# Cached value rows finished inside the shared up projection, residual rows re-timed, row sums gated on one table

## The chip, the cores and the metric

The kernel is one program that runs on all 8 cores of a Trainium2 chip, each core with its own share of the tokens. The metric is the device time of the slowest core in microseconds (us). A core has TensorE for matmuls (PE, its weight loads PEld), VectorE (DVE), ScalarE (ACT), GpSimd (POOL) and SyncE (SP), which here only issues transfers. All queues of a core share 16 DMA engines. A load of weights is issued by POOL and converts float32 in HBM to bf16 in SBUF on its way.

## The reference, cut to what matters

```python
def decoder_layer(x, ssm_state, ssm_conv_state, ffn_conv_state, p):
    h = rms_norm(x, p["norm_mix_pre"])
    proj = h @ p["w_in"]                                   # gate u | gate v | SSD z | x,B,C | dt
    gate_out, chunk_v = chunk_spatial_gate(a_u, a_v, ...)  # chunk_v: layer-normed v, also an output
    ssm_out, new_ssm, new_ssm_conv = ssd_mixer(z, xbc, dt_raw, ssm_state, ...)
    mix = jnp.concatenate([gate_out, ssm_out], axis=-1) @ p["w_out"]
    x = x + rms_norm(mix, p["norm_mix_post"])
    f, new_ffn_conv = conv_ffn(rms_norm(x, p["norm_ffn_pre"]), ffn_conv_state, ...)
    x = x + rms_norm(f, p["norm_ffn_post"])
    return x, new_ssm, new_ssm_conv, new_ffn_conv, chunk_v

def chunk_spatial_gate(a_u, a_v, ln_g, ln_b, w_s, b_s):
    u = jax.nn.gelu(a_u, approximate=False)
    v = layer_norm(jax.nn.gelu(a_v, approximate=False), ln_g, ln_b)
    s = jnp.einsum("hts,bnshd->bnthd", tril(w_s), v) + b_s
    return u * s, v[:, start:]                             # the second value is the cached value rows
```

The width is 2048, the FFN width 5632. Each core has 1024 prompt tokens and 128 sample tokens. Outputs are the new rows, the states and the cached value rows of the last chunk (`chunk_v`), for prompt and sample.

## The kernel before, in words

**Stages.** A core goes through a list of stages: a light pass over the preceding tokens (L1, L2), then for two token groups A (512 columns) and B (642 columns: prompt and sample) the stages x, z, s (the state-space part), g (the gate) and w (the output projection). Then follows one shared up projection (`up`) for both groups and the down projections dA and dB. Within an engine the order is the order of the program. Engines wait on each other's semaphores only.

**Weights.** There are four weight slots. POOL issues every weight load (line 2136), in the order of use, and each waits until PE is done with the block four places earlier. So POOL is always just three blocks ahead of PE, and all that blocks POOL delays the loads behind it. In `up` there are 18 blocks for A alone (t = 0 to 17), then 26 for A and B together (t = 18 to 43; the names AB or shared blocks are used below) and 18 for B alone. In dA each output tile takes two blocks of 22 matmuls.

**Banks.** In `up`, PE rotates over 6 PSUM banks. An A part takes 2 and a B part 4, so one shared block uses all six once, and a bank is used again one block later. DVE frees a bank with the taps of the convolution (lines 1962 to 1980). `mult` (line 1983) then multiplies the two halves and writes the activation tile `actT`.

**Residual rows of B.** After the output projection the rows of B stand in `mo["B"]`. POOL adds the residual (`pool_x1`, line 2190) from eight `xr` buffers that SP loads (line 2462), then DVE and ACT form the second norm, DVE writes `h2["B"]` (line 1932), and SP stores `mo["B"]` to an internal tensor `x1d["B"]` (line 2469): the first eight as soon as their additions are done, the rest after `h2["B"]`. The memory of `mo["B"]` is taken over by `actT["B"]` and by the state buffers `SJ`, so `mult` of the blocks 18 and 19 of B and POOL's first state load (line 2292) wait for these stores. DVE also needs `fcv`, the cached convolution rows, at the first B block; SP loads it between the `xr` loads (line 2459).

**States.** From t = 18 on, POOL loads one half state per block (line 2295) and scales it one block later (line 2302), PE makes its product, DVE adds it, ACT stores it.

**Cached value rows.** In gate B ACT writes the normalised v to `cvx` in HBM. They still need the scale and shift of the layer norm. SP does this after the last up block in four rounds r (line 2477 on): load four tiles `cvs`, wait for POOL, store two tiles, and wait for those stores before the next round. POOL does `pool_cv` (lines 2317 and 2319) in stage dA, after the weight loads of the output tiles f = 1, 4, 7, 10.

**Final rows.** For y of A, SP loads x1 tiles and stores results (lines 2489 and 2493) around POOL's additions in dB. After them it loads the 16 tiles of x1 of B (12 to 15 at line 2498, and 0 to 11, which lie on `fo["A"]`, at line 2501), all needed by the final additions.

**The gate's row sums.** `rows()` in `pe_gate` multiplies the masked spatial weights with ones. DVE makes the masked tables in four steps for B (`wsl` 0 and 1: prompt; 2 and 3: sample), then normalises three tiles of v, then forms `Q` from the row sums (line 1821).

Of the kernel before, what the change touches and what calls it, by code (L numbers as in the profile page):

```python
# [104 lines left out]
def emit(nc, tables, strict):  # L105
# [88 lines left out]
    def fit(gaps, *tiles):  # L194
# [3 lines left out]
        for (name, shape, dt) in tiles:  # L198
# [9 lines left out]
            else:  # L208
# [76 lines left out]
    cvs = place(32.25, "cvs", [128, 4, 512])  # L285
# [7 lines left out]
                "xr": [place(63.5 + 2.5625 * i, "xr", [128, 642]) for i in range(8)]}}  # L293
# [25 lines left out]
    xr_in = [sig("xr_in%d" % i) for i in range(8)]  # L319
    x1_out = sig("x1_out")  # L320
    x1b_out = [sig("x1b_out%d" % i) for i in range(2)]
    y_out = sig("y_out")
    x1b_in = sig("x1b_in")
# [414 lines left out]
    def pe_gate(pe, g):  # L738
# [13 lines left out]
        def rows():  # L752

            pe.wait_ge(dq.h, dq.of("ws", g))
# [1197 lines left out]
    def dve_up(v):  # L1952
# [231 lines left out]

    def pool_x1(pl, g, f):
        r = CH[g]["xr"]
        s = f % len(r)
# [117 lines left out]
    def pool_up(pl):  # L2305
        for t in range(len(UP_BLOCKS)):
# [4 lines left out]
            pool_state(pl, t)  # L2311

# [26 lines left out]
    def gpsimd_prog(pl):  # L2339
# [5 lines left out]
        for n, st in enumerate(STAGES):  # L2345
# [49 lines left out]
    def sync_prog(s):  # L2395
# [60 lines left out]
        s.wait_ge(mm.h, mm.of("mo", "B", 15, 1))  # L2456
        for f in range(16):
            if f == 8:
                s.dma_start(out=fcv[:, :, :], in_=fconvT[:, :, :]).then_inc(aux_in.h, aux_in.dma("fconv"))
            if f >= 8:  # L2460
                s.wait_ge(po.h, po.of("x1", "B", f - 8))
            s.dma_start(out=CH["B"]["xr"][f % 8][:, :], in_=xres["B"][f, :, :]
                        ).then_inc(xr_in[f % 8].h, xr_in[f % 8].dma("x1", "B", f))
        for f in range(16):
            if f < 8:
                s.wait_ge(po.h, po.of("x1", "B", f + 8))
            else:
                s.wait_ge(dq.h, dq.of("h2", "B", 15))
            s.dma_start(out=x1d["B"][f, :, :], in_=mo["B"][:, f, :]).then_inc(x1b_out[f // 8].h, x1b_out[f // 8].dma("all"))
        s.wait_ge(de.h, de.of("fconv", "B", UP_TAIL[-1], 1, 1))  # L2470
        s.dma_start(out=o_fconv_p[:, :, :], in_=hist_f[:, :, :]).then_inc(misc_out.h, misc_out.dma("fconv"))
        s.dma_start(out=o_fconv_s[:, :, :], in_=fcv[:, :, :]).then_inc(misc_out.h, misc_out.dma("fconv"))
        s.wait_ge(cvx_out.h, cvx_out.of("all"))
        s.wait_ge(mm.h, mm.of("up", "B", UP_TAIL[-1], 1, 1))
        for r in range(4):
# [6 lines left out]
            for x in range(2):  # L2482
                s.dma_start(out=o_cv["ps"[x]][:, r, :], in_=cvs[:, x, :]).then_inc(cv_out.h, cv_out.dma(r))
        s.wait_ge(misc_out.h, misc_out.of("fconv"))
        for f in range(20):
# [5 lines left out]
            if f >= 4:  # L2491
                s.wait_ge(po.h, po.of("y", "A", f - 4))
                s.dma_start(out=yT["A"][f - 4, :, :], in_=fo["A"][:, f - 4, :]).then_inc(y_out.h, y_out.dma("A", f - 4))
        s.wait_ge(cv_out.h, cv_out.of(3))
        for o in x1b_out:
            s.wait_ge(o.h, o.of("all"))
        for f in (12, 13, 14, 15):
            s.dma_start(out=FI["B"]["x1"][f][:, :], in_=x1d["B"][f, :, :]).then_inc(x1b_in.h, x1b_in.dma("all"))
        s.wait_ge(y_out.h, y_out.of("A", 15))
        for f in range(12):  # L2500
# [178 lines left out]
```

## Time and profile before

| | us |
|---|---|
| median of 3 runs | 2592.44 (2590.5 to 2722.25) |
| the profiled execution | 2577.72 |
| span of its slowest core (core 6) | 2576.1 |
| spans of all cores | 2560.9 to 2576.1 |

Busy in the span: PE 2307.2 us (90%), DVE 1377.6, ACT 853.2, POOL 679.6. The profiled execution is 14.7 us shorter than the median of the runs, so the rows below are to be set against 2577.7, and what they give is then carried over to the median. A busy share is a mean over many stages: what matters is where PE stands still and which engine or transfer released it. Rows of the timeline give the start and the length of a run of instructions, and in brackets the idle time before it with what ended it.

### The profile page before, as it was taken

The numbers are of one execution on the slowest core, as the hardware profiler recorded it, in microseconds if no ns is written. First come the engines' busy times: TensorE is split into PE (matmuls) and PEld (weight loads), VectorE is DVE, ScalarE is ACT, GpSimd is POOL, SyncE is SP. The second block draws the span as 40 slices with busy tenths as digits, with TensorE's granted clock in tenths as the row PEclk, the third lists the DMA queues.
The fourth block names the chain that finished last, engine by engine and source line by source line (L and its number), as shares of the span: only waits on it lengthen the run. The fifth ranks groups of instructions, "written<-read, shape, count | busy, mean of one in ns | idle before, by whom it ended". The sixth has DMA issues, their size and how long they took to land.

```text
span 2576.1 us, 44434 instructions; the slowest of 8 cores (2560.9 to 2576.1 us)
## 1 busy us (share of the span) xinstructions
PE 2307.2 (90%) x15805; PEld 1482.0 (58%) x15905; DVE 1377.6 (53%) x2851; ACT 853.2 (33%) x1494; POOL 679.6 (26%) x733
## 2 busy tenths in 40 slices
PE   3888899988998899877999979999999999879995
PEld 1467787547545565555667435555555675335773
DVE  3667433774335835873321587888888974000113
ACT  2656542542225534452121333333333332101110
POOL 0336531550002723540200230111111301120223
PEclk9999898998999999998999989999999999989997
DMA  8666585326985873249867998555555987878998
GB/s 208 119 149 115 104 159 99 66 46 140 191 154 122 192 141 67 52 95 189 159 128 151 193 191 156 124 131 131 131 131 132 208 156 142 169 145 154 169 185 184
DMA packets 82440, 365.73 MB, mean 142 GB/s; under 512 B 9264, under 2 KB 17712, under 8 KB 57648
## 3 DMA queue, kind: packets, MB, share of 16 engines
q0 software_dynamic: 43056, 266.49, 58.4%
q1 hardware_dynamic: 34560, 79.62, 10.9%
q10 hardware_dynamic: 4608, 16.78, 1.8%
q8 instruction: 131, 2.15, 0.3%
q14 instruction: 85, 0.70, 0.1%
HBM read 569.47 MB, written 43.07 MB: 238 GB/s over the span
## 4 chain that ended last, share of the span: by engine, by line
PE 68%; DVE 10%; DMA 9%; issue 6%; ACT 3%; POOL 2%; POOLq 1%; SPq 0%; DVEq 0%; ACTq 0%
PE psum L903 24%; PE psum L847 10%; PE psum L926 9%; PE psum L479 7%; PE psum L562 5%; PE psum L785 4%; PE psum L609 3%; DMA t_cvs<-lnrep 3%; DMA o_cv_s<-t_cvs 1%; DMA t_wslot<-w_up 1%; DMA t_wv<-wsTs 1%; DVE t_caccb L1559 1%; DMA t_xst<-xl 1%; DMA t_wslot<-w_down 1%; DMA t_sjb<-sstT 1%
## 5 line engine op out<-in xcount | busy, mean ns | idle before, releaser
L903 PE MATMUL psum<-t_h,t_wslot 128*128 128x512 bf16 (+2 forms) x4209 | 699.6, 327 | 7.6 <-DMA t_wslot<-w_up 6.0
L903 PEld LDWEIGHTS psum<-t_h,t_wslot 128*128 128x128 bf16 x4224 | 410.6, 97 | 296.4 <-issue 15.5
L926 PE MATMUL psum<-t_actT,t_wslot 128*128 128x321 bf16 (+1 forms) x1936 | 331.9, 334 | 27.7 <-DMA t_wslot<-w_down 25.7
L1405 ACT ACTIVATE t_fa<-psum,t_cpk 128x510 f32<-128x510 f32 (+2 forms) x264 | 176.2, 670 | 432.5 <-PE psum L903 351.4
L926 PEld LDWEIGHTS psum<-t_actT,t_wslot 128*128 128x128 bf16 x1936 | 190.2, 98 | 169.7 <-issue 43.4
L847 PE MATMUL psum<-t_mix,t_wslot 128*128 128x321 bf16 (+1 forms) x1525 | 256.3, 330 | 5.7 <-ACT t_accw L1354 3.1
L2027 DVE TENSOR_TENSOR t_accf<-t_accf,t_sqf 128x510 f32<-128x510 f32 (+2 forms) x32 | 27.5, 859 | 350.1 <-ACT t_sqf L1433 350.1
L847 PEld LDWEIGHTS psum<-t_mix,t_wslot 128*128 128x128 bf16 x1536 | 151.0, 98 | 109.7 <-issue 7.5
L1962 DVE SCALAR_TENSOR_TENSOR t_fa<-psum,t_cpk,t_fa 128x510 f32<-128x510 f32 (+2 forms) x264 | 150.6, 570 | 112.8 <-ACT t_fa L1405 111.3
L2146 POOL TENSOR_TENSOR t_cacc<-t_cacc,t_caccb 128x512 f32<-128x512 f32 (+2 forms) x88 | 116.6, 1326 | 237.9 <-DVE t_caccb L1559 142.3
L2136 POOL DMA_DIRECT2D t_wslot<-w_up x62 | 35.1, 566 | 504.8 <-PE psum L903 471.8
L1973 DVE SCALAR_TENSOR_TENSOR t_fa<-psum,t_cpk,t_fa 128x510 f32<-128x510 f32 (+2 forms) x264 | 150.3, 569 | 18.7 <-DVE t_fa L1962 0.5
L479 PE MATMUL psum<-t_hL,t_wslot 128*128 128x258 bf16 (+2 forms) x951 | 151.5, 318 | 0.8 <-issue 0.4
L1559 DVE SCALAR_TENSOR_TENSOR t_cacc<-psum,t_cpk,t_cacc 128x512 f32<-128x512 f32 (+2 forms) x88 | 65.8, 748 | 151.3 <-ACT t_caccb L1109 111.8
L1429 ACT COPY t_fo<-psum 128x321 f32<-128x321 f32 (+1 forms) x48 | 23.0, 479 | 348.3 <-PE psum L926 318.4
L479 PE MATMUL psum<-t_hB,t_wslot 128*128 128x322 bf16 (+1 forms) x768 | 111.3, 304 | 17.2 <-DVE t_sconv L1577 17.1
L479 PEld LDWEIGHTS psum<-t_hL,t_wslot 128*128 128x128 bf16 x960 | 94.9, 101 | 46.2 <-issue 5.1
L1104 ACT ACTIVATE t_cacc<-psum,t_cpk 128x512 f32<-128x512 f32 (+2 forms) x88 | 70.8, 805 | 139.5 <-PE psum L479 139.5
L479 PEld LDWEIGHTS psum<-t_hB,t_wslot 128*128 128x128 bf16 x768 | 74.4, 98 | 54.5 <-issue 23.6
L2136 POOL DMA_DIRECT2D t_wslot<-w_down x64 | 34.4, 538 | 270.2 <-PE psum L926 213.8
L479 PE MATMUL psum<-t_hA,t_wslot 128*128 128x259 bf16 (+1 forms) x768 | 89.1, 279 | 2.9 <-DVE t_caccb L1559 2.9
L1892 DVE TENSOR_TENSOR t_accw<-t_accw,t_sqw 128x512 f32<-128x512 f32 (+1 forms) x30 | 22.8, 759 | 127.6 <-ACT t_sqw L1354 127.5
(307 smaller groups left out, 3570.3 us busy)
## 6 DMA issues: line engine op xcount, KB each, us to landing
t_wslot<-w_in POOLq DMA_DIRECT2D x76, 1024.0 KB, 9.8
t_wslot<-w_up POOLq DMA_DIRECT2D x62, 1024.0 KB, 9.8
t_wslot<-w_down POOLq DMA_DIRECT2D x64, 704.0 KB, 12.1
t_wslot<-w_out POOLq DMA_DIRECT2D x32, 1024.0 KB, 12.5
t_wslot<-w_v POOLq DMA_DIRECT2D x16, 1024.0 KB, 9.9
t_sj<-sstT POOLq DMA_DIRECT2D x32, 512.0 KB, 10.4
o_sst_s<-t_sj ACTq DMA_DIRECT2D x32, 512.0 KB, 6.8
t_xst<-xl SPq DMA_DIRECT2D x16, 512.0 KB, 15.5
```

The costliest lines, as they stand in the source:

```text
L479: o = pe.matmul(psf[:, r0:r0 + n], W[:, (half * 16 + k) * 128:(half * 16 + k + 1) * 128], H[g][:, k, c0:c0 + n], start=(k == 0), stop=(k = ...
L562: o = pe.matmul(bk[:, 0:n], W[:, kk * 128:(kk + 1) * 128], H[g][:, k, c0:c0 + n], start=(k == 0), stop=(k == 15))
L609: o = pe.matmul(bk, h[:, k, c0:c0 + 128], W[:, (k % 8) * 512:(k % 8 + 1) * 512], start=(k == 0), stop=(k == 15))
L785: o = pe.matmul(bk[:, 0:n], W[:, kk * 128:(kk + 1) * 128], H[g][:, k, c0:c0 + n], start=(k == 0), stop=(k == 15))
L847: o = pe.matmul(bk[:, 0:n], W[:, k * 128:(k + 1) * 128], mix[g][:, k, c0:c0 + n], start=(i == 0), stop=(i == 31))
L903: o = pe.matmul(bk[:, 0:n], W[:, kk * 128:(kk + 1) * 128], h[:, k, c0:c0 + n], start=(k == 0), stop=(k == 15))
L926: o = pe.matmul(bk[ck][:, 0:n], W[:, k * 128:(k + 1) * 128], actT[g][:, kk, c0:c0 + n], start=(kk == 0), stop=(kk == 43))
L1405: a.activation(fa[q][z][:, o0:o0 + w], pb("fconv", g, c, z, ck)[:, 2:2 + w], AF.Identity, bias=fcw[:, ch, 3:4], scale=fcw[:, ch, 2:3]).the ...
L1559: o = v.scalar_tensor_tensor(out, src, w(3 - d), out, MUL, ADD)
L1962: v.scalar_tensor_tensor(out, bk[:, 1:1 + npr], w(1), out, MUL, ADD).then_inc(dq.h, dq.ev())
L1973: o = v.scalar_tensor_tensor(out, bk[:, 0:npr], w(0), out, MUL, ADD)
L2146: pl.tensor_tensor(cacc[u % 3][:, o:npr], cacc[u % 3][:, o:npr], caccb[g][u % 2][:, o:npr], ADD).then_inc(po.h, po.ev("conv", g, c))
```

## The change

1. **Cached value rows.** `cvs` moves from offset 32.25 KB to 96.5 KB, the place of the tiles 3 to 6 of `mo["B"]`. SP starts the four rounds when the stores of the tiles 0 to 6 of `x1d["B"]` have landed. POOL does the rounds in `up`, after its state work of t = 24, 28, 32 and 36, and none in dA. `mult` of the first B-only block waits for the last store of the rounds.
2. **Stores and loads of B's residual rows.** There are twelve `xr` buffers instead of eight. The first four, on the memory of `x1A`, are loaded before the end of the output projection of B. `fcv` is loaded after all sixteen. The stores of `x1d["B"]` all come after `h2["B"]`, tiles 7 to 15 first. `mult` of block 18 waits for these nine, POOL's first state load for the other seven.
3. **Loads of the final rows.** Tiles 12, 13 and 14 of B are loaded at the start of dA, 15 and 0 to 5 among the loads and stores of y of A, and only 6 to 11 after them.
4. **Row sums.** `rows()` waits for the prompt's half of the masks (`wsl` 1), and the wait for all of them is in the first `spatial`.

```diff
-    cvs = place(32.25, "cvs", [128, 4, 512])
+    cvs = place(96.5, "cvs", [128, 4, 512])
...
-                "xr": [place(63.5 + 2.5625 * i, "xr", [128, 642]) for i in range(8)]}}
+                "xr": [place(139.75 + 2.5625 * i, "xr", [128, 642]) for i in range(4)]
+                + [place(63.5 + 2.5625 * i, "xr", [128, 642]) for i in range(8)]}}
...
         def rows():
-            pe.wait_ge(dq.h, dq.of("ws", g))
+            pe.wait_ge(dq.h, dq.of("wsl", g, 1))
...
         def spatial(h):
             if h == 0:
                 pe.wait_ge(de.h, de.of("Q", g, 15))
+                pe.wait_ge(dq.h, dq.of("ws", g))
...
         def mult(c, g, u):
-            if g == "B" and c in (UP_A, UP_A + 1):
-                v.wait_ge(x1b_out[c - UP_A].h, x1b_out[c - UP_A].of("all"))
+            if (c, g) == (UP_A, "B"):
+                v.wait_ge(x1b_out[0].h, x1b_out[0].of("all"))
+            if (c, g) == (UP_TAIL[0], "B"):
+                v.wait_ge(cv_out.h, cv_out.of(3))
...
             if m == 0:
-                pl.wait_ge(x1b_out[0].h, x1b_out[0].of("all"))
+                pl.wait_ge(x1b_out[1].h, x1b_out[1].of("all"))
...
             pool_state(pl, t)
+            if t in CV_T:
+                pool_cv(pl, CV_T.index(t))
+    CV_T = (24, 28, 32, 36)
...
-                    if g == "A" and f % 3 == 1 and f < 12:
-                        pool_cv(pl, f // 3)
...
-        s.wait_ge(mm.h, mm.of("mo", "B", 15, 1))
         for f in range(16):
-            if f == 8:
-                s.dma_start(out=fcv[:, :, :], in_=fconvT[:, :, :]).then_inc(aux_in.h, aux_in.dma("fconv"))
-            if f >= 8:
+            k = xr_slot("B", f)
+            if f == 4:
+                s.wait_ge(mm.h, mm.of("mo", "B", 15, 1))
+            if f >= 12:
                 s.wait_ge(po.h, po.of("x1", "B", f - 8))
...
+        s.dma_start(out=fcv[:, :, :], in_=fconvT[:, :, :]).then_inc(aux_in.h, aux_in.dma("fconv"))
+        s.wait_ge(dq.h, dq.of("h2", "B", 15))
+        for f in list(range(7, 16)) + list(range(7)):
+            o = x1b_out[0 if f >= 7 else 1]
+            s.dma_start(out=x1d["B"][f, :, :], in_=mo["B"][:, f, :]).then_inc(o.h, o.dma("all"))
         s.wait_ge(cvx_out.h, cvx_out.of("all"))
-        s.wait_ge(mm.h, mm.of("up", "B", UP_TAIL[-1], 1, 1))
+        s.wait_ge(x1b_out[1].h, x1b_out[1].of("all"))
         for r in range(4):
...
+        s.wait_ge(mm.h, mm.of("up", "B", UP_TAIL[-1], 1, 1))
+        for f in (12, 13, 14):
+            s.dma_start(out=FI["B"]["x1"][f][:, :], in_=x1d["B"][f, :, :]).then_inc(x1b_in.h, x1b_in.dma("all"))
...
+            if f == 4:
+                s.dma_start(out=FI["B"]["x1"][15][:, :], in_=x1d["B"][15, :, :]).then_inc(x1b_in.h, x1b_in.dma("all"))
+            if f == 15:
+                s.wait_ge(ya_out[0].h, ya_out[0].of("all"))
+            if 15 <= f < 18:
+                for k in (2 * f - 30, 2 * f - 29):
+                    s.dma_start(out=FI["B"]["x1"][k][:, :], in_=x1d["B"][k, :, :]).then_inc(x1b_in.h, x1b_in.dma("all"))
+        s.wait_ge(ya_out[1].h, ya_out[1].of("all"))
+        for f in range(6, 12):
             s.dma_start(out=FI["B"]["x1"][f][:, :], in_=x1d["B"][f, :, :]).then_inc(x1b_in.h, x1b_in.dma("all"))
```

## Rows read from the trace of the kernel before

**Rows 1.** Page, part 4: the chain that ended last, by engine.
```profile
PE 68%; DVE 10%; DMA 9%; issue 6%; ACT 3%; POOL 2%; POOLq 1%; SPq 0%; DVEq 0%; ACTq 0%
```

**Rows 2.** Waits of PE from 1420 us on: total, times, longest.
```profile
PE psum L926 <- DMA t_wslot<-w_down: 25.7, 4, 8.2
PE psum L882 <- DVE t_accw L1911: 11.2, 1, 11.2
PE psum L903 <- DMA t_wslot<-w_up: 6.0, 3, 3.8
...
PE psum L946 <- DMA t_wslot<-w_down: 5.5, 2, 3.0
```

**Rows 3.** Windows: PE, PEld, DVE, ACT, POOL busy (count), granted clock, DMA share, GB/s.
```profile
1592.00:1983.00 391.00, 389.69 (x2349) 230.24 (x2373) 319.87 (x689) 126.07 (x195) 74.03 (x74) 1.00 0.57 132
...
2196.00:2229.80 33.80, 33.80 (x156) 14.99 (x154) 4.20 (x3) 3.25 (x6) 8.66 (x9) 1.00 0.76 147
...
2275.00:2290.00 15.00, 15.00 (x57) 6.22 (x58) 0.69 (x1) 1.08 (x2) 1.05 (x2) 0.81 1.01 162
```

**Rows 4.** Timeline of PE in stage dA: start, length, line, count, idle before.
```profile
2179.02 50.77 PE L926 MATMUL psum<-t_actT,t_wslot 128*128 128x510 bf16 x220 [3.05 <-DMA t_wslot<-w_down]
2236.39 30.35 PE L926 MATMUL psum<-t_actT,t_wslot 128*128 128x510 bf16 x132 [6.59 <-DMA t_wslot<-w_down]
2274.96 31.52 PE L926 MATMUL psum<-t_actT,t_wslot 128*128 128x510 bf16 x132 [8.23 <-DMA t_wslot<-w_down]
...
2314.32 30.91 PE L926 MATMUL psum<-t_actT,t_wslot 128*128 128x510 bf16 x132 [7.84 <-DMA t_wslot<-w_down]
```

**Rows 5.** Timeline of POOL in stage dA, around the second round and before.
```profile
2168.88 1.05 POOL L2136 DMA_DIRECT2D t_wslot<-w_down  x2 [11.86 <-issue]
...
2221.52 2.34 POOL L2317 TENSOR_TENSOR t_cvs<-t_cvs 128x1024 f32<-128x1024 f32 x1 [9.74 <-DMA t_cvs<-lnrep]
...
2226.57 1.65 POOL L2136 DMA_DIRECT2D t_wslot<-w_down  x3
```

**Rows 6.** Chain of waits, two weight loads in dA and at the end.
```profile
2304.25 9.94 DMA t_wslot<-w_down
...
2516.78 12.58 DMA t_wslot<-w_down
```

**Rows 7.** Transfers in the window from 2500 to 2550 us: count, size, median landing.
```profile
t_x1r<-x_B SPq DMA_DIRECT2D x12, 321.0 KB, 21.6
t_wslot<-w_down POOLq DMA_DIRECT2D x3, 704.0 KB, 13.9
```

**Rows 8.** Timeline of DVE in a shared block, the same operation twice.
```profile
1604.91 0.24 DVE L1969 SCALAR_TENSOR_TENSOR t_fa<-t_fcv,t_cpk,t_fa 128x16 f32<-128x16 f32 x1
...
1609.29 2.19 DVE L1969 SCALAR_TENSOR_TENSOR t_fa<-t_fcv,t_cpk,t_fa 128x16 f32<-128x16 f32 x1
```

**Rows 9.** Timelines of SP and DVE at the first shared blocks.
```profile
1582.43 6.72 SPq L2469 DMA_DIRECT2D x_B<-t_mo  x8
...
1598.22 0.82 DVE L1993 TENSOR_TENSOR t_actT<-t_fa 128x642 bf16<-128x642 f32 x1
```

**Rows 10.** Transfers of B's rows: stores from 1575 us, loads from 2460 us.
```profile
x_B<-t_mo SPq DMA_DIRECT2D x8, 321.0 KB, 9.9
...
t_x1r<-x_B SPq DMA_DIRECT2D x4, 321.0 KB, 30.1
```

**Rows 11.** Timeline of PE in the first blocks of the up projection.
```profile
1456.34 55.69 PE L903 MATMUL psum<-t_h,t_wslot 128*128 128x512 bf16 x251 [1.06 <-DMA t_wslot<-w_up]
```

**Rows 12.** Timelines of DVE and PE in gate B.
```profile
1172.43 1.23 DVE L1810 TENSOR_TENSOR t_wsTp<-t_wv,t_cpk 128x1024 bf16<-128x1024 f32 x1 [2.97 <-DMA t_wv<-wsTp]
...
1186.98 4.21 DVE L1821 SCALAR_TENSOR_TENSOR t_Q<-psum,t_cpk,t_Q 128x128 f32<-128x128 f32 x16
...
1185.15 1.01 PE L760 MATMUL psum<-t_wsTp,t_onesb 128*128 128x128 bf16 x8 [10.91 <-DVE t_wsTs L1810]
1188.24 0.58 PE L760 MATMUL psum<-t_wsTp,t_onesb 128*128 128x128 bf16 x4 [2.08 <-DVE t_Q L1821]
```

More of the change, by code:

```diff
@@ L318, in emit @@
     q_in = sig("q_in")
-    xr_in = [sig("xr_in%d" % i) for i in range(8)]
+    xr_in = [sig("xr_in%d" % i) for i in range(12)]
     x1_out = sig("x1_out")
@@ L322, in emit @@
     y_out = sig("y_out")
+    ya_out = [sig("ya_out%d" % i) for i in range(2)]
     x1b_in = sig("x1b_in")
@@ L2183, in pool_lite, with xr_slot @@
             pl.tensor_scalar(St[:, :], St[:, :], flg[:, 0:1], None, MUL).then_inc(po.h, po.ev("Stf"))
+    def xr_slot(g, f):
+        return f % 4 if g == "A" else (f if f < 12 else f - 8)
     def pool_x1(pl, g, f):
         r = CH[g]["xr"]
-        s = f % len(r)
+        s = xr_slot(g, f)
         pl.wait_ge(dq.h, dq.of("xn", g, f))
@@ L2455, in sync_prog @@
         s.wait_ge(dq.h, dq.of("h2", "A", 15))
-        s.wait_ge(mm.h, mm.of("mo", "B", 15, 1))
         for f in range(16):
-            if f == 8:
-                s.dma_start(out=fcv[:, :, :], in_=fconvT[:, :, :]).then_inc(aux_in.h, aux_in.dma("fconv"))
-            if f >= 8:
+            k = xr_slot("B", f)
+            if f == 4:
+                s.wait_ge(mm.h, mm.of("mo", "B", 15, 1))
+            if f >= 12:
                 s.wait_ge(po.h, po.of("x1", "B", f - 8))
[L2462 to L2472, printed above, removed]
+            s.dma_start(out=CH["B"]["xr"][k][:, :], in_=xres["B"][f, :, :]).then_inc(xr_in[k].h, xr_in[k].dma("x1", "B", f))
+        s.dma_start(out=fcv[:, :, :], in_=fconvT[:, :, :]).then_inc(aux_in.h, aux_in.dma("fconv"))
[3 more added lines that the diff above has]
+            s.dma_start(out=x1d["B"][f, :, :], in_=mo["B"][:, f, :]).then_inc(o.h, o.dma("all"))
         s.wait_ge(cvx_out.h, cvx_out.of("all"))
-        s.wait_ge(mm.h, mm.of("up", "B", UP_TAIL[-1], 1, 1))
+        s.wait_ge(x1b_out[1].h, x1b_out[1].of("all"))
         for r in range(4):
@@ L2483, in sync_prog @@
                 s.dma_start(out=o_cv["ps"[x]][:, r, :], in_=cvs[:, x, :]).then_inc(cv_out.h, cv_out.dma(r))
+        s.wait_ge(de.h, de.of("fconv", "B", UP_TAIL[-1], 1, 1))
+        s.dma_start(out=o_fconv_p[:, :, :], in_=hist_f[:, :, :]).then_inc(misc_out.h, misc_out.dma("fconv"))
+        s.dma_start(out=o_fconv_s[:, :, :], in_=fcv[:, :, :]).then_inc(misc_out.h, misc_out.dma("fconv"))
         s.wait_ge(misc_out.h, misc_out.of("fconv"))
+        for o in x1b_out:
+            s.wait_ge(o.h, o.of("all"))
+        s.wait_ge(mm.h, mm.of("up", "B", UP_TAIL[-1], 1, 1))
+        for f in (12, 13, 14):
+            s.dma_start(out=FI["B"]["x1"][f][:, :], in_=x1d["B"][f, :, :]).then_inc(x1b_in.h, x1b_in.dma("all"))
         for f in range(20):
@@ L2491, in sync_prog @@
             if f >= 4:
+                o = ya_out[(f - 4) // 8]
                 s.wait_ge(po.h, po.of("y", "A", f - 4))
[L2493 to L2500, printed above, removed]
+                s.dma_start(out=yT["A"][f - 4, :, :], in_=fo["A"][:, f - 4, :]).then_inc(o.h, o.dma("all"))
+            if f == 4:
[7 more added lines that the diff above has]
+        for f in range(6, 12):
             s.dma_start(out=FI["B"]["x1"][f][:, :], in_=x1d["B"][f, :, :]).then_inc(x1b_in.h, x1b_in.dma("all"))
@@ L2508, in sync_prog @@
                 s.dma_start(out=yT["B"][f, :, c0:c0 + n], in_=fo["B"][:, f, c0:c0 + n]).then_inc(y_out.h, y_out.dma("B", f))
-        for o in (misc_out, y_out, x1_out, *x1b_out, cvx_out, cv_out, *st_out):
+        for o in (misc_out, y_out, *ya_out, x1_out, *x1b_out, cvx_out, cv_out, *st_out):
             s.wait_ge(o.h, o.n)
```

## The prediction

> **What bounds the kernel now.** I read the chain of waits first: by engine PE holds 68% of it and transfers 9% [rows 1]. So the kernel is bound by TensorE, and an edit gains only what it takes from the places where PE stands still. The waits of PE come next. From 1420 us on there are four of any size: 25.7 us for weights in dA, 11.2 us for DVE's sum of squares in `up`, 6.0 us for weights early in `up`, and 5.5 us for weights in the last tiles of dB [rows 2]. The shared blocks of `up` have none: PE is busy 389.69 of 391 us there, at full granted clock [rows 3].
>
> The reader is to see in the timeline of PE that the stalls of 6.59, 8.23 and 7.84 us in dA come at an even distance of some 39 us [rows 4], and in POOL's timeline what stands before them: POOL waits 9.74 us for `cvs`, multiplies, and then issues three weight loads back to back, because PE had freed those slots long ago [rows 5]. PE has used up its three blocks of advance and waits until the first of these has landed, for instance 9.94 us after its issue [rows 6]. The first stall, 3.05 us, is of another kind. It follows two loads issued together at 2168.88, behind 11.86 us in which POOL's trace names nothing it waited for; no `cvs` wait is involved [rows 4, 5].
>
> **Cached value rows out of dA.** The three stalls go: 6.59 + 8.23 + 7.84 = 22.7 us. The clock comes on top. After a stall, in which PE stood still, the granted clock is 0.81 over the next 15 us, a mixture of 1.2 and 2.4 GHz; without one it is 1.00, all at 2.4 GHz [rows 3]. At full clock a matmul takes 33.80 / 156 = 0.2167 us, so 132 take 28.6 us. The runs behind the three stalls took 30.35, 31.52 and 30.91 us, in sum 7.0 us more [rows 3, 4]. Will weights keep up without the waits? In the undisturbed window transfers are busy at a share of 0.76 [rows 3], so yes. I take 29.7 us, with 22.7 as the lower bound if the clock falls for another reason.
>
> The first stall stays, and may grow. SP now reaches its x1 loads right at the start of dA, seven of them instead of the first `cvs` round. Weight loads landed in 13.9 us in the median beside twelve such loads [rows 7], against 9.94 [rows 6]: a loss between 0 and 4 us. I take 2. The Trainium skill says in "DMA: Bandwidth & Descriptors", section "Queues, rings and completion order", that each DMA engine takes turns between the queues that have work, a packet at a time. By that rule alone a weight load beside a full SP queue could take up to twice its 9.94 us, which would make the loss 10 us and the sum below 22; the 13.9 us of the trace speak for a milder sharing.
>
> **The same work in `up`.** POOL's two operations cost some 5 us per round (2.34 us for the first, 2226.57 - 2221.52 for both) [rows 5]. POOL issues the block's weight load and the state work before them, and has three blocks in advance, some 48 us at 98 matmuls or 16.3 us each [rows 3]. The rounds are four blocks, 65 us, apart, and a whole round took about 39 us [rows 4], so `cvs` should be there when POOL asks. Cover for the POOL time: POOL is busy only 74 of 391 us [rows 3]. Cost 0. If that cover is gone, a late round costs what it exceeds 48 us by, since the loads behind it are w_up loads.
>
> DVE pays too. Its operation on `fcv` takes 0.24 us alone and 2.19 us where it meets POOL's scaling of a state [rows 8]. Eight operations of up to 2.6 us could hold DVE 20 us in all, in four portions of 5. DVE has 391 - 319.87 = 71 us free in these blocks, 2.9 us per block [rows 3], and six banks let PE run ahead, so a portion of 5 us is caught up in two blocks. I take 0. This is what the Trainium skill states in "SBUF — State Buffer", section "SBUF: two separate sides": GpSimd and a DVE operation with two SBUF inputs share a port pair that is locked for a whole instruction. The trace agrees, with 0.24 against 2.19 us; by the rule, if nothing covered it, the sum would be 20 us smaller.
>
> **Stores after `h2["B"]`.** The stores issue at 6.72 / 8 = 0.84 us each from 1582.43 [rows 9], so the nine that `mult` of block 18 needs are issued by 1590. They land after 9.9 us, the median of the stores there, or after 30.1 us, the slowest row of such tiles [rows 10]: at 1600 or at 1620. `mult` ran at 1598.22 [rows 9], so DVE is held 2 to 22 us. Behind it on DVE stand the taps of the next block, which free banks. DVE had just freed a bank that PE uses again one block later, at about 1608 (block 19 runs from 1592 and takes 16.3 us less the state's two matmuls), so some 10 us are free. PE loses 0 in the one case and 12 us in the other. The wait of `mult` of block 19 is dropped and costs nothing either way. I take 1 us, nearer to the 9.9 us row because it is the same transfer in the same place. POOL's first state load waits for the other seven, issued by 1596 and landing around 1606 to 1612. It needs no weight load before the 48 us of advance are gone: 0. The state is then scaled just when DVE wants it, in the worst case some us late, inside the same 10 us.
>
> **First blocks of `up`.** Four `xr` loads come earlier, and `fcv` and eight stores leave this stretch or move back in it. The 1.06 us for weights at 1456 should go: 1 us [rows 11]. The other 4.9 us of the 6.0 [rows 2] are worth nothing, because PE then waits 11.2 us for DVE's last sums anyway. These depend on DVE, ACT and POOL passing tiles around, which the change leaves alone. `fcv`, now behind the last `xr` load, is needed only at the first block of B, six blocks or more later: 0. Bounds of this part: 0 and 6.
>
> **The gate's row sums.** DVE's second prompt mask ends at 1173.7, so PE could form the first two row sums some 11 us earlier than 1185.15. But their reader is DVE's `Q`, which starts at 1186.98, behind the sample masks and the three normalisations in DVE's own order; PE's third row sum at 1188.24 waits for `Q` [rows 12]. Both stay where they are. The stall of 10.9 us only moves behind two row sums. Gain 0. PE restarts 3.1 us later after the pause, and at half speed for those 3.1 us it would lose at most 1.5. I take a loss of 0.5 us. Group A has only the prompt's table: 0.
>
> **The tail.** The last weight load is issued at 2516.78 and lands 12.58 us later [rows 6], beside twelve x1 loads of 321 KB [rows 7]. Six are left there. If it lands like the 9.94 us one [rows 6], the end moves 2.6 us; if the moved six delay others, 0; if both stalls go, 5.5 [rows 2]. I take 2.5.
>
> **Sum.** 29.7 - 2 + 0 - 1 + 1 - 0.5 + 2.5 = 29.7, say 30 us. From the profiled 2577.7 this gives 2548. The median of the runs stands 14.7 us above the profiled execution, so I forecast 2592.4 - 30 = 2562 us.
>
> **Rivals.**
> - Contention takes a part back: the start of dA loses 4 us, the tail gives nothing, and PE loses the 12 us of slow stores. Gain 30 - 2 - 2.5 - 11 = 14, or 2578 us. For it: landings of 21.6 and 30.1 us [rows 7, 10]. Against it: these belong to stretches full of transfers, and in the shared blocks their share is 0.57 [rows 3].
> - The clock doesn't come back and the tail gives nothing: 30 - 7 - 2.5 = 20, or 2572. The clock of 1.00 in the window without a stall [rows 3] is against it.
> - Half shares at the start of dA: a weight load takes 2 x 9.94 us [rows 6] beside SP's loads, the loss is 10 instead of 2 and the gain 22, or 2570. This is the turn-taking rule of the Trainium skill's page on DMA; the 13.9 us [rows 7] are against it.
> - The port holds DVE with no cover, 20 us [rows 5, 8]: 2582. Against it are the 71 us that DVE has free.
> - More than forecast: the start of dA loses nothing, the tail gives 5.5 and `up` all 6.0: 30 + 2 + 3 + 5 = 40, or 2552.
> - The other side, slower: the nine stores land so late that `mult` of block 18 holds DVE. It begins to cost at 1608 and eats the whole gain only if they land at 1638, 48 us after issue; at 60 us the kernel would take 2604. The slowest row of 30.1 us is far from it.
> - The change does nothing at all: only if POOL still waited in `up` as in dA; PE's three blocks last 48 us there and 3 x 22 x 0.2167 = 14.3 in dA, which speaks against it.
>
> **How the numbers follow.** Forecast 2562 with its neighbourhood of 5 us: 0.50. Clock rival 0.12, contention 0.10, half shares 0.04, port 0.04, more than forecast 0.14, slower or nothing 0.06. The range reaches from 2547, a little below the best case, to 2580, past contention. Two per cent are 52 us, about what a measurement of this kernel can tell from no change. No case gains so much, and only very late stores or a different level of the runs would lose it. So within 2% gets 0.92, faster 0.05, slower 0.03.
>
> **What would show it.** In the changed profile: no stall of PE for w_down above 4 us in dA except the first, near 3 to 7 us; clock 1.00 in the rest of dA; POOL's `cvs` operations in four shared blocks with no idle time for `cvs` before them; `fcv` operations of DVE near 2 us or more beside them; `mult` of block 18 released by a store; no PE stall in the shared blocks; the row sums near 1174 with `Q` at its old time; the last weight load landing in about 10 us. A PE stall for w_up or for DVE's taps in the shared blocks would make the forecast wrong, and so would new stalls for weights in dB where the moved x1 loads now run.

## The result and the profile after

The changed kernel takes 2565.02 us (median of 4 runs), the kernel before 2591.47 beside it. The ratio is 0.9889, 95% interval [0.9858, 0.9921]: 28.8 us less, between 20 and 37, so within 2%. The forecast was 30 us less, at 2562 us. Some executions run slow, with one die (four cores) or both at a lower granted clock: ratios are of undisturbed executions only, so they are not the quotient of two medians, and for e6 to e9, where each execution had a slow die, there is no ratio and only cores 0 to 3 are read. The profiled execution took 2567.33 us; its slowest core, core 4, has a span of 2565.8, and the cores lie between 2536.9 and 2565.8.

Waits of PE from 1420 us on in the kernel after, core 4 (total, times, longest), against [rows 2]:

```profile
PE psum L885 <- DVE t_accw L1914: 12.0, 1, 12.0
PE psum L906 <- DVE t_fa L1976: 9.2, 3, 4.7
PE psum L929 <- DMA t_wslot<-w_down: 9.0, 6, 3.8
PE psum L949 <- DMA t_wslot<-w_down: 6.5, 2, 4.0
```

The weight stalls of line 926 (now 929) fell from 25.7 us to 9.0, of which 3.8 stand in dB. The wait for DVE's sums stayed, and the one in the tail did not shrink on this core. Of the 9.2 us for DVE's taps (`t_fa`) only the 4.7 are new; the other two stalls, 3.79 and 0.78 us, stand shortly ahead of the wait for the sums, where the kernel before has 3.78 and 1.16 us put down to weights.

Timeline of PE in stage dA after, against [rows 4] (start, length, count, idle before):

```profile
2168.51 19.24 PE L929 MATMUL psum<-t_actT,t_wslot 128*128 128x510 bf16 x88 [0.79 <-DVE t_fa L1976]
2189.95 4.93 PE L929 MATMUL psum<-t_actT,t_wslot 128*128 128x510 bf16 x22 [2.20 <-DMA t_wslot<-w_down]
2195.30 4.93 PE L929 MATMUL psum<-t_actT,t_wslot 128*128 128x510 bf16 x22 [0.42 <-DMA t_wslot<-w_down]
2201.05 4.93 PE L929 MATMUL psum<-t_actT,t_wslot 128*128 128x510 bf16 x22 [0.82 <-DMA t_wslot<-w_down]
2206.84 9.70 PE L929 MATMUL psum<-t_actT,t_wslot 128*128 128x510 bf16 x44 [0.85 <-DMA t_wslot<-w_down]
2217.41 109.88 PE L929 MATMUL psum<-t_actT,t_wslot 128*128 128x510 bf16 x506 [0.87 <-DMA t_wslot<-w_down]
```

The three stalls at a distance of 39 us are gone, and 506 matmuls run in 109.88 us, 0.2172 us each. What is left lies at the start: 5.2 us in five pieces. The windows of the shared blocks and of the two parts of dA say the same by the clock (columns as in [rows 3]):

```profile
1600.00:1985.00 385.00, 379.13 (x2276) 223.51 (x2298) 312.12 (x660) 121.81 (x188) 89.04 (x78) 0.99 0.66 155
2168.00:2217.00 49.00, 43.73 (x198) 18.95 (x198) 4.75 (x12) 5.40 (x10) 4.76 (x9) 1.00 0.90 181
2217.00:2327.00 110.00, 109.59 (x506) 49.11 (x506) 7.61 (x11) 11.90 (x22) 12.15 (x23) 1.00 0.92 157
```

The granted clock is 1.00 (2.4 GHz) in both parts of dA, where 0.81 stood behind each stall before [rows 3]. POOL's timeline shows one of the four rounds at its new place, with no idle time in brackets:

```profile
1701.48 1.92 POOL L2311 TENSOR_TENSOR t_sj<-t_sj,t_Ej 128x1024 f32<-128x1024 f32 x1
1703.35 2.36 POOL L2330 TENSOR_TENSOR t_cvs<-t_cvs 128x1024 f32<-128x1024 f32 x1
1705.85 2.35 POOL L2332 TENSOR_TENSOR t_cvs<-t_cvs 128x1024 f32<-128x1024 f32 x1
1716.46 0.59 POOL L2141 DMA_DIRECT2D t_wslot<-w_up  x1 [8.26 <-PE psum L906]
```

DVE pays for it as the row of before let expect (timeline of DVE, the `fcv` operations one block earlier and beside that round):

```profile
1685.09 2.26 DVE L1972 SCALAR_TENSOR_TENSOR t_fa<-t_fcv,t_cpk,t_fa 128x16 f32<-128x16 f32 x1
...
1701.20 4.56 DVE L1972 SCALAR_TENSOR_TENSOR t_fa<-t_fcv,t_cpk,t_fa 128x16 f32<-128x16 f32 x1
1706.30 1.95 DVE L1981 SCALAR_TENSOR_TENSOR t_fa<-t_fcv,t_cpk,t_fa 128x32 f32<-128x32 f32 x1
```

These are 6.5 us for two operations that take 0.24 us each without POOL. The first is held by POOL's state scaling and its first `cvs` operation in a row. One block earlier, with the scaling alone, the two took 2.26 and 0.24 us, so the round adds 4.0 us. A DVE operation held for the length of POOL's is what the Trainium skill states in "SBUF — State Buffer", section "SBUF: two separate sides"; the trace agrees, with 4.56 against 0.24 us.

The new wait is the one for the stores. DVE's timeline, SP's timeline and the chain of waits at the first shared block:

```profile
1617.84 0.83 DVE L1998 TENSOR_TENSOR t_actT<-t_fa 128x642 bf16<-128x642 f32 x1 [15.22 <-DMA x_B<-t_mo]
```

```profile
1586.77 17.75 SPq L2478 DMA_DIRECT2D x_B<-t_mo  x16
```

```profile
1594.18 23.44 DMA x_B<-t_mo
```

```profile
1620.33 15.02 PE L906 MATMUL psum<-t_h,t_wslot 128*128 128x512 bf16 x80 [4.66 <-DVE t_fa L1976]
```

`mult` of block 18 stands 15.22 us, and PE, one block later, 4.66 us. On the other cores DVE stands 4.8 to 16.1 us and PE 0 to 5.6. The standing is not all of the loss: in the 14.9 us behind the stall the granted clock is 0.82, against 1.00 in the next block (windows of core 4):

```profile
1620.40:1635.30 14.90, 14.90 (x80) 8.43 (x82) 13.73 (x39) 5.23 (x9) 1.62 (x4) 0.82 0.62 144
1635.70:1651.40 15.70, 15.70 (x97) 9.34 (x97) 11.40 (x28) 4.93 (x8) 4.44 (x4) 1.00 0.96 218
```

**Stages of all runs.** One profiled execution is one sample, so I set the starts of PE's matmuls in every core's trace side by side, as means over the cores. The names e1 to e11 are the experiments below; e9 is the changed kernel once more. Columns: gate B to output projection B; that to `up`; start of `up` to the second-norm sums of B; those to the first state product; first to last state product (shared blocks); to dA; dA up to the mean of A's final rows; dB up to its last four blocks; these blocks, up to PE's last matmul. The first of the tail's two stalls stands ahead of these blocks, in dB. The lower part has cores 0 to 3 alone, with those of before under it.

```
                 gate   wout  up>cmx  cmx>sn0  shared  >dA    dA     dB    last
before          110.4  156.5  117.6    78.1    444.4  88.9  211.0  150.1  33.3
after           111.7  157.1  117.4    81.2    444.4  88.9  183.1  153.6  32.7
e1_loads_old    111.6  157.1  117.5    80.2    446.5  88.9  180.2  153.4  32.6
e2_stores_old   111.4  157.1  117.6    78.4    444.4  88.9  182.4  154.9  32.1
e3_cv_alone     111.3  156.8  118.1    79.4    444.5  88.9  180.6  153.5  33.1
e4_rows_alone   111.9  156.6  118.4    78.0    444.4  88.9  212.9  154.0  34.2
e5_pool_end     110.2  156.5  117.4    79.3    444.5  88.9  178.9  149.4  31.3
e10_best_again  111.4  156.5  117.4    77.8    444.4  88.9  178.1  153.1  33.4
e11_cv_again    111.6  157.1  118.4    77.9    444.4  88.9  180.9  154.1  33.0
cores 0 to 3:
e6_best         111.5  156.5  117.4    77.7    444.4  88.9  178.4  152.7  33.0
e7_rounds_dense 111.2  157.0  117.4    80.1    444.4  88.9  183.1  150.1  33.3
e8_all_stores   111.1  156.8  117.4    91.6    444.4  88.9  182.4  153.7  32.6
e9_after_again  111.6  157.0  117.4    80.0    444.4  88.9  181.6  149.7  32.5
before                              78.1                 210.8  150.7  33.6
```

From before to after dA gives 27.9 us and the way to the first state product takes 3.1. dB varies between 149.4 and 154.9 us whatever its code is: with the loads of before it lies from 150.1 to 154.1, with the moved ones from 149.4 to 154.9. So nothing shows that the 3.5 us that it seems to lose belong to the change. The columns add up to only 20.2 us less for the changed kernel, since the profiled execution of before was a short one; against e4_rows_alone, which differs from before in the row sums alone, they add up to 29.2. A stall for weights in dB as after (3.80 us on core 4) stands in e4_rows_alone too, whose transfers there are those of before (3.82 us on core 4); [rows 2] come from an execution that had none on its slowest core.

### The profile page after: what moved, and what is told of

Its sections match the earlier page's. It is cut to its first block, busy times and chain, and to the rows that moved or that the text cites. A ratio compares the mean times of both kernels' runs of the same rounds, so it can differ in the third digit from the quotient of the medians.

```text
span 2565.8 us, 44420 instructions; the slowest of 8 cores (2536.9 to 2565.8 us)
## 1 busy us (share of the span) xinstructions
PE 2301.0 (90%) x15805; PEld 1480.0 (58%) x15905; DVE 1374.5 (54%) x2851; ACT 854.0 (33%) x1494; POOL 678.9 (26%) x733
## 4 chain that ended last, share of the span: by engine, by line
PE 68%; DVE 12%; DMA 7%; issue 7%; ACT 3%; POOL 1%; POOLq 1%; SPq 0%; DVEq 0%; ACTq 0%
PE psum L906 23%; PE psum L850 10%; PE psum L929 9%; PE psum L481 7%; PE psum L564 5%; PE psum L788 4%; PE psum L611 3%; DMA t_wslot<-w_down 2%; DMA t_x1r<-x_A 1%; DVE t_caccb L1562 1%; DMA t_wv<-wsTs 1%; DMA t_xst<-xl 1%; DMA x_B<-t_mo 1%; DVE t_accw L1914 1%; DMA t_sjb<-sstT 1%
## 5 line engine op out<-in xcount | busy, mean ns | idle before, releaser
L929 PE MATMUL psum<-t_actT,t_wslot 128*128 128x321 bf16 (+1 forms) x1936 | 323.2, 328 | 10.7 <-DMA t_wslot<-w_down 9.0
L2141 POOL DMA_DIRECT2D t_wslot<-w_up x62 | 35.2, 567 | 444.4 <-PE psum L906 411.0
## 6 DMA issues: line engine op xcount, KB each, us to landing
t_xst<-xl SPq DMA_DIRECT2D x16, 512.0 KB, 14.9
```

Source lines behind the costliest of these rows:

```text
L929: o = pe.matmul(bk[ck][:, 0:n], W[:, k * 128:(k + 1) * 128], actT[g][:, kk, c0:c0 + n], start=(kk == 0), stop=(kk == 43))
```

## The experiments

**The value rows alone.** The kernel before with part 1 only. SP starts the rounds when the first eight stores of `x1d["B"]` have landed, and `mult` of the first B-only block waits for their end:

```diff
-    cvs = place(32.25, "cvs", [128, 4, 512])
+    cvs = place(96.5, "cvs", [128, 4, 512])
...
+            if t in CV_T:
+                pool_cv(pl, CV_T.index(t))
...
-                    if g == "A" and f % 3 == 1 and f < 12:
-                        pool_cv(pl, f // 3)
```

> The kernel before with part 1 alone: the cached value rows are finished in the shared up projection, from the moment the first eight stores of B's rows have landed; stores, residual loads, final loads and row sums are as before. Theory of the separate steps: the whole gain is in dA (from PE's first matmul of dA to the mean over A's final rows: 211 us before, mean of the cores, to 181 to 183), the stretch from the second mean of up to the first state product stays at 78 us, dB up to its last four blocks stays at 150 us, so the time is 28 to 30 us below the kernel before, 2 to 5 us better than the whole change. Rival A (contention is a matter of the cores running without pauses, not of where the loads stand): dB grows to 153 or 154 us here too, and this kernel is no faster than the whole change. Rival B (the value rows disturb up): the shared blocks take longer than 444.4 us.

> The same kernel as e3_cv_alone: the kernel before with the value rows alone moved into up. Theory: this part alone carries the whole gain, so the ratio is 0.988 to 0.989, like that of the full change, and dA takes near 180 us. Rival (the other three parts carry a share): a ratio of 0.991 or more.

The first run gave 2558.49 and 2563.47 us, against 2591.24 for the kernel before. The second gave a ratio of 0.9873 [0.9849, 0.9897] from two executions, 32.8 us, and dA took 180.6 and 180.9 us. Part 1 alone has all of the gain that could be measured; the other three parts together add nothing, and the interval of the full change, [0.9858, 0.9921], covers the same value. That it would be 2 to 5 us better than the whole change is not shown. dB came at 153.5 us and not at 150, as rival A had it, but e4_rows_alone, whose dA has all its pauses, has 154.0, so the missing pauses are not the reason.

**The row sums alone.** The kernel before with part 4:

```diff
-            pe.wait_ge(dq.h, dq.of("ws", g))
+            pe.wait_ge(dq.h, dq.of("wsl", g, 1))
...
                 pe.wait_ge(de.h, de.of("Q", g, 15))
+                pe.wait_ge(dq.h, dq.of("ws", g))
```

> The kernel before with part 4 alone: the gate's row sums wait for the prompt's half of the masks. Theory: DVE's Q starts at the same distance from the start of gate B, because it stands behind the sample masks and the normalisations in DVE's own order; the two first row sums move some 11 us forward and nothing else; 0 to 1.5 us slower, which is no difference that these runs can show. Rival E (the wait was worth its 10.9 us): the time falls by 8 to 11 us and gate B is that much shorter.

The ratio is 1.0001 [0.9983, 1.0018]. PE's timeline (core 1) has the stall where it was said to go, behind the first two row sums:

```profile
1175.59 0.61 PE L760 MATMUL psum<-t_wsTp,t_onesb 128*128 128x128 bf16 x8
1189.21 0.59 PE L760 MATMUL psum<-t_wsTp,t_onesb 128*128 128x128 bf16 x4 [13.02 <-DVE t_Q L1822]
```

Rival E falls. Since this kernel is no faster or slower than before, it serves as a second profile of before: its dB of 154.0 us shows how far an execution scatters.

**The stores as before.** The changed kernel with the first eight stores again as soon as their additions are done, `mult` of the blocks 18 and 19 waiting for eight each and POOL's first state load for the first eight:

```diff
-        s.wait_ge(dq.h, dq.of("h2", "B", 15))
-        for f in list(range(7, 16)) + list(range(7)):
+        for f in range(16):
+            if f < 8:
+                s.wait_ge(po.h, po.of("x1", "B", f + 8))
+            else:
+                s.wait_ge(dq.h, dq.of("h2", "B", 15))
```

> The whole change with the stores of B's rows as before: the first eight as soon as their additions are done, the other eight after the second norm, and the waits of the multiplications of blocks 18 and 19 and of POOL's first state load as before. Theory: the wait of 15 us of DVE for a store is gone, no PE stall for taps of DVE at the first shared blocks, and the stretch from the second mean of up to the first state product is 78 us on every core instead of 77.7 to 85.7 (mean 81.1): 3 us faster than the whole change on the mean, up to 7 on the slowest core. Rival D (the stretch before it pays for it): the stores compete with weights between 1490 and 1550 us and the stretch up to the second mean grows from 117.5 us by as much.

The ratio is 0.9878 [0.9851, 0.9905], not apart from the change's, but the stage shows it: 78.4 us to the first state product against 81.2. On its page's core PE runs through (timeline of PE):

```profile
1569.70 59.34 PE L906 MATMUL psum<-t_h,t_wslot 128*128 128x512 bf16 x337
```

DVE there waited for no store, and the stretch before did not pay for it (117.6 us), against rival D. So the new stall is the price of issuing all sixteen stores at once. The other kernels bear it out: with the sixteen stores at once this stage took 79.3 to 81.2 us, with the old order 77.7 to 78.4, but for the 79.4 of e3_cv_alone. There the granted clock was 0.91 from 1560 to 1623 us on cores 6 and 7, while PE was busy all the time and DVE waited for no store.

**More stores for the same wait.** `mult` of block 18 waits for all sixteen stores instead of nine:

```diff
-                v.wait_ge(x1b_out[0].h, x1b_out[0].of("all"))
+                for o in x1b_out:
+                    v.wait_ge(o.h, o.of("all"))
```

> The whole change, with the multiplication of block 18 waiting for all sixteen stores of B's rows instead of nine. Theory (DVE may be held about 10 us before PE feels it, and from there on PE loses one for one): the other seven stores land 5 to 9 us later, so the PE stall for DVE's taps grows by that, and the stretch from the second mean to the first state product goes from 81 to 86 to 90 us, and the time up by 5 to 8 us. Rival (the stall at that place comes from late weights or the state load of POOL, not from the multiplication): no change beyond 1 us.

> The whole change once more, on the chip of the others of this call, as the measure for them. Step theory: again 81 us before the first state product, 183 us in dA, with no pause for the value rows, and small stalls for weights in its first 50 us; dB shows how much of the 153.6 us, against 150.1 in the one profile of the kernel before, belongs to the execution and not to the change: if it lies anywhere from 149 to 155, the moved x1 loads cost nothing that can be seen there.

On cores 0 to 3 the stage took 91.6 us, against 80.0 for the changed kernel on the same chip: 11.6 us more, and more than the 5 to 9 expected. Waits of DVE and PE on core 0:

```profile
DVE t_actT L1999 <- DMA x_B<-t_mo: 23.1, 1, 23.1
```

```profile
PE psum L906 <- DVE t_fa L1976: 17.1, 3, 12.6
```

The longest PE stall of 12.6 us, the one behind `mult`, against 23.1 us of DVE leaves 10.5 us of cover; on core 4 of the changed kernel it is 15.22 - 4.66 = 10.6 us. The cover of 10 us in the prediction is confirmed. Past it PE stands a microsecond for each one of DVE, and some clock is lost behind it: the stage of this core took 92.0 us, 14.2 more than the 77.8 of a core without such a stall.

**The final-row loads as before.** The changed kernel with part 3 undone: none of B's x1 loads at the start of dA or among those of y of A, the tiles 12 to 15 after the last row of y of A, and the other twelve once its stores have landed:

```diff
-        for f in (12, 13, 14):
-            s.dma_start(...)
...
-            if f == 4:
-                s.dma_start(...)                # tile 15
...
-            if 15 <= f < 18:
-                for k in (2 * f - 30, 2 * f - 29):
-                    s.dma_start(...)
...
-        for f in range(6, 12):
+        for f in (12, 13, 14, 15):
+            s.dma_start(...)
+        for o in ya_out:
+            s.wait_ge(o.h, o.of("all"))
+        for f in range(12):
```

> The whole change without part 3: the final x1 rows of B are loaded as before, 12 to 15 after the last rows of A and 0 to 11 after their stores. Theory of the separate steps: dB up to its last four blocks falls back from 153.6 us (mean of the cores) to 150, the weight stall at the start of dA falls to some 3 us, and the last blocks take about 33 us as in both kernels, so 3 to 5 us faster than the whole change. Rival A (contention without pauses, wherever the loads stand): dB stays at 153 to 154 us, no gain. Rival C (the tail was helped by part 3): the last blocks grow by 2 to 3 us and take the gain back.

The ratio is 0.9891 [0.9864, 0.9918], the same: the 3 to 5 us expected are not there, and dB stayed at 153.4. dA took 180.2 us against 183.1, the last blocks 32.6 against 32.7. Single executions scatter by as much as these differences, so I set PE's stalls for weights side by side in all kernels, as means over the cores and then over the kernels (in dA without e5, e6 and e10, which move POOL's mark, and without before and e4):

| us | six of B's loads at the end | twelve |
|---|---|---|
| stalls for weights in dA | 4.4 (4.2 to 4.6, 5 kernels) | 2.9 (2.6 to 3.2, 3 kernels) |
| both stalls in the tail of dB | 5.2 (4.3 to 6.5, 6 kernels) | 6.9 (6.3 to 7.5, 7 kernels) |
| landing of the last weight load | 11.3 (9.9 to 13.2) | 13.7 (12.7 to 14.5) |

So part 3 costs some 1.5 us of standing at the start of dA and gives 1.7 us back in the tail, which the two stalls of core 4 alone (6.5 us, against 5.5 before) do not show. Together they are nothing that the time could show.

**The first stall of dA.** In every trace POOL has a gap at the end of `up`. After, core 4, POOL's timeline and the chain:

```profile
2168.27 0.53 POOL L2141 DMA_DIRECT2D t_wslot<-w_down  x1 [8.25 <-PE psum L906]
2180.70 1.05 POOL L2141 DMA_DIRECT2D t_wslot<-w_down  x2 [11.90 <-issue]
```

```profile
2181.22 13.94 DMA t_wslot<-w_down
...
2200.78 16.50 DMA t_wslot<-w_down
```

The gap stands where POOL's mark for the end of a stage (`stage_end`, a drain) is in the program, and two loads follow it late and together. I put the mark ahead of the last three weight loads that POOL issues in `up`:

```diff
         for t in range(len(UP_BLOCKS)):
-            pool_load(pl)
+            if t < len(UP_BLOCKS) - UP_LATE:
+                pool_load(pl)
...
+    UP_LATE = 3
...
+                if g == "A":
+                    pool_load(pl, UP_LATE)
```

> The whole change, with POOL's end-of-stage mark of up moved ahead of its last three weight loads, so that the gap of 11.9 us without a named cause in POOL's trace falls where PE has about 27 us of B-only blocks in its slots. Theory (the gap belongs to POOL's stage end, and the first stall of dA follows from it): the gap moves to about three blocks before dA, the load of dA's fifth block is issued as soon as PE frees its slot, and the 2 to 3 us stall with some 3 us of lower clock behind it shrinks; dA takes 178 to 180 us instead of 183, the time falls by 3 to 4 us. Rival F (the gap belongs to the first loads of the new stage, such as its code, not to the stage end): the gap stays at the start of dA, dA stays at 183. Rival G (SP's seven x1 loads alone make the stall): the gap moves, but weights still land too late and dA stays within 1 us of 183.

POOL's timeline (core 6) shows the mark inside a wait for PE that is there anyway:

```profile
2131.34 0.53 POOL L2141 DMA_DIRECT2D t_wslot<-w_down  x1 [8.25 <-PE psum L906]
2141.89 0.53 POOL L2141 DMA_DIRECT2D t_wslot<-w_down  x1 [10.02 <-PE psum L906]
2148.90 0.53 POOL L2141 DMA_DIRECT2D t_wslot<-w_down  x1 [6.48 <-PE psum L906]
```

dA took 178.9 us, 4.2 less than after, and PE's stalls for weights in it 1.5 us against 4.6, though all seven x1 loads still stand at its start; against rivals F and G, most of the first stall comes from the mark. The ratio is 0.9872 [0.9855, 0.9890], not apart from that of the change.

**All rounds at once.** The four rounds at t = 24 to 27, so that POOL meets `cvs` tiles that have not landed:

```diff
-    CV_T = (24, 28, 32, 36)
+    CV_T = (24, 25, 26, 27)
```

> The whole change with the four rounds of the value rows at t = 24, 25, 26 and 27 instead of every fourth block. A block takes 16.1 us and a round some 20 to 25 us (stores landed 5 us after POOL, then four loads, then 5 us of POOL), so POOL waits in three of them and falls 15 to 25 us behind. Theory (three blocks of weights, 48 us, cover such a lag): POOL shows idle time released by cvs loads, PE shows no stall in the shared blocks, which take 444.4 us as before, and the time is that of the whole change. Rival (POOL's lag reaches PE, by weights or by late states): the shared blocks grow by up to the lag, 10 to 25 us.

POOL now waits in `up` as it did in dA (timeline, core 0):

```profile
1739.97 2.35 POOL L2330 TENSOR_TENSOR t_cvs<-t_cvs 128x1024 f32<-128x1024 f32 x1 [13.49 <-DMA t_cvs<-lnrep]
...
1765.48 2.35 POOL L2330 TENSOR_TENSOR t_cvs<-t_cvs 128x1024 f32<-128x1024 f32 x1 [17.68 <-DMA t_cvs<-lnrep]
```

Yet the shared blocks took 444.4 us, as ever, and dA 183.1; the time itself was not measured. The same kind of wait that cost 6 to 8 us per round in dA costs nothing here: the three blocks of advance last 48 us. It is the block length at the new place that hides the work, not the distance of the rounds.

**The best of it.** The changed kernel with the stores and final-row loads of before, and POOL's mark early (the edits of e2, e1 and e5 together):

> The whole change with its stores as before, its final x1 loads as before and POOL's end-of-stage mark ahead of the last three loads of up. If the three effects add, against the whole change: 3 us in the stretch before the first state product (78 instead of 81), 5 us in dA (178 instead of 183, the stall at its start and the small ones behind it gone), nothing in dB and at the end, so 8 us faster than the whole change on the mean of the cores and a ratio to the kernel before of 0.985 to 0.986. Rival (the slowest core hides it, since clocks and landings differ from run to run by that much): the stages shrink but the time of the slowest core is within 3 us of the whole change.

> The same kernel as e6_best: the changed kernel with the stores and the final-row loads of part 2 and 3 as they were before, and POOL's mark for the end of the stage up ahead of the last three weight loads. Theory (the gain is the value rows, and the first stall of dA is POOL's gap of 11.9 us at the stage's end): dA near 178 us on all cores, no idle of DVE for a store at the first shared block, 77 to 79 us from the second mean to the first state product, and a ratio to the kernel before near 0.986. Rival (the moved loads and stores of the change are worth something after all): dB and the last blocks grow by 2 us or more and the ratio stays at 0.989.

dA took 178.4 and 178.1 us, 77.7 and 77.8 us led to the first state product, as expected. In PE's timeline of the second run (core 1) dA is one piece:

```profile
2158.74 152.87 PE L929 MATMUL psum<-t_actT,t_wslot 128*128 128x510 bf16 x704 [0.79 <-DVE t_fa L1976]
```

All 704 matmuls of dA ran in 152.87 us, 0.2171 each at full clock: nothing is left to gain there. But the ratio is 0.9884 [0.9864, 0.9904], where near 0.986 was expected, beside 0.9873 for the value rows alone on the same chip. The stages add up to 5 us less than those of that run in one execution each, and the runs do not confirm it. With twelve loads at the end again, its two tail stalls are 6.4 us, against 5.4 in the changed kernel. No version is shown to beat the change.

## Why the prediction was right, and where it was not

The forecast gain of 30 us was measured as 28.8, with an interval from 20 to 37. That tells the forecast from the contention rival (14 us) and from no change, but not from the rivals at 20 and 22 us; these are settled by the stages. By its steps:

- **Value rows out of dA, 29.7 us.** Right, with the clock included. dA lost 27.9 us net of its slower start (forecast 29.7 - 2 = 27.7), and 211.0 - 180.6 = 30.4 us where only the value rows move. The rival that the clock stays down falls: it was 1.00 over the 110 us of the window.
- **Start of dA, -2 us.** Right in size. Three of the seven loads are B's, and e1 takes them away: 183.1 - 180.2 = 2.9 us, and 0.7 to 2.9 over all such pairs of executions. The landings were not: the forecast took 9.94 to 13.9 us, and the weight loads on the path took 13.94 and 16.50. By the turn-taking rule (the Trainium skill, "DMA: Bandwidth & Descriptors", "Queues, rings and completion order") I had allowed 2 x 9.94 = 19.9 us and a loss of 10. The slowest load of that stretch came near it, 18.4 us, and the loss was 3 all the same: POOL issues these loads every 5 to 7 us, so about three are on their way at once, and a longer landing is not a loss of the same length.

```profile
t_wslot<-w_down POOLq DMA_DIRECT2D x1, 704.0 KB, 18.4
```

- **The same work in `up`, 0.** Right. 444.4 us before and after, with and without waiting for `cvs`. The round added 4.0 us to DVE's `fcv` operations, where 5 was taken, and it was covered.
- **Stores after `h2["B"]`, -1 us.** The margin was right and the landing mis-sized: I took 9.9 us, the median of eight stores [rows 10], and the releasing store took 23.44 us. A median was the wrong figure even for eight, since `mult` needs the last one. In the kernel before the last of the eight (issued at 1588.75 us) took 12.9 us:

```profile
x_B<-t_mo SPq DMA_DIRECT2D x1, 321.0 KB, 12.9
```

  So eight stores took 19.3 us from the first issue to the last landing, and 15.5 to 20.3 over the cores. At that pace nine take 17 to 23 us (an estimate from these figures), which would have held DVE 2 to 7 us on core 4, within the cover. Measured were 20.5 to 31.8 us over the cores, and 30.9 on core 4. The bytes ahead in the queue explain cores 0, 2 and 6, where PE lost nothing, and not the other five. What made their stores 8 us slower no run tells apart. PE lost 3.1 us on the mean (81.2 - 78.1), 1 to 2 in the other kernels with these stores, and e2 gives it back.
- **First blocks of `up`, +1 us.** The stage to the second norm took 117.4 to 117.6 us in all kernels with part 2's `xr` loads, and 117.6 to 118.4 in the four without, 0.7 us on the mean. The wait for DVE's sums stayed, 12.0 us, as said. Right within what can be seen.
- **Row sums, -0.5 us.** Nothing to be measured, 1.0001. The stall moved behind the first row sums as forecast.
- **The tail, +2.5 us.** Right in kind, a third too large: 1.7 us, by the table under e1. On core 4 the trace shows none of it. Its stalls are 3.98 and 2.54 us, the last load is issued at 2502.86 and lands 13.58 us later, 12.58 before [rows 6]; the timeline of PE and the chain:

```profile
2506.29 7.85 PE L949 MATMUL psum<-t_actT,t_wslot 128*128 128x321 bf16 x44 [3.98 <-DMA t_wslot<-w_down]
2516.68 13.84 PE L949 MATMUL psum<-t_actT,t_wslot 128*128 128x321 bf16 x88 [2.54 <-DMA t_wslot<-w_down]
```

```profile
2502.86 13.58 DMA t_wslot<-w_down
```

  The six loads left at the end are not beside it, as they are issued only at 2519.42. The six moved ones are: issued from 2446.91 on, among the stores of y of A, they took 50.1 us in the median to land, so they still filled SP's queue when the last weight load ran (timeline of SP; transfers issued from 2440 to 2470 us):

```profile
2519.42 2.88 SPq L2518 DMA_DIRECT2D t_x1r<-x_B  x6
```

```profile
t_x1r<-x_B SPq DMA_DIRECT2D x6, 321.0 KB, 50.1
```

In sum the steps gave 27.9 - 3.1 + 0.7 + 1.7 = 27.2 us, against 29.7. The misses are 2 us at the stores and 0.8 in the tail. One sign that the prediction itself had named as speaking against it did come: PE stalled for DVE's taps in the shared blocks, 4.66 us. It was the stores step, and it stayed small beside the 29.7 us of part 1. The other sign, stalls for weights in dB, came too (3.8 us on core 4), but the kernels without the moved loads have them as well: 2.5 us on the mean over the cores with either placing. Of the contention rival (2578 us) the pieces came in part: 2.9 of 4 us at the start of dA and 3.1 of 12 at the stores; its third piece, a tail that gives nothing, did not.

## What to carry to other kernels

Put side work on an engine that also feeds weights where its advance, counted in microseconds, is longest: here three blocks are 48 us in the shared blocks and 14 us in dA, and the same waits cost nothing in one place and 30 us in the other. Size a wait for a burst of transfers by the landing of its last one, with all bytes ahead of it in the queue, and take that as a lower bound: here it gave 17 to 23 us and five of eight cores took 28 to 32. Judge an effect of 1 or 2 us by the means over all cores of several kernels: the slowest core of one execution showed a tail 1 us worse, where the means show it 1.7 us better.

## What was not expected

- POOL's end-of-stage mark takes 11.9 us where a weight load has just been issued, and is free where a wait for PE covers it (10.02 us of idle time in place of the usual 8.25).
- On two cores of e1 the granted clock fell inside the shared blocks, where PE did not stand still. Windows of core 6:

```profile
1700.00:1800.00 100.00, 100.00 (x581) 57.81 (x579) 79.74 (x172) 31.10 (x48) 20.91 (x20) 0.94 0.62 144
1800.00:1900.00 100.00, 100.00 (x605) 58.50 (x604) 87.89 (x178) 31.81 (x49) 29.72 (x24) 1.00 0.67 151
```

PE is busy all of both windows and does 581 matmuls in one and 605 in the other. This is where the mean of 446.5 us in the table comes from. The 0.91 on two cores of e3 is of the same kind; what makes the clock fall there stays open.
- dB takes 149.4 to 154.9 us from one execution to the next with no relation to the code, so a few microseconds in that stage cannot be read from a single profile.
